# One block for the experts, their overflow, the combine, both norms and the next projection, with the first products split by token halves

### What does this kernel compute?

```python
def rmsnorm(x, g):
    x32 = x.astype(jnp.float32)
    y = x32 * lax.rsqrt(jnp.mean(x32 * x32, axis=-1, keepdims=True) + EPS)
    return (y * g.astype(jnp.float32)).astype(x.dtype)
...
    def expert_step(acc, ws):
        wg, wu, wd, gate_col = ws
        y = (jax.nn.silu(hf @ wg) * (hf @ wu)) @ wd
        return acc + gate_col[:, None] * y, None
    acc0 = jnp.zeros_like(hf)
    out, _ = lax.scan(expert_step, acc0, (w_gate, w_up, w_down, combine.T))
    return out.reshape(bsz, seq, d)
...
                           conv_w[l], a_log[l], dt_bias[l], gdn_norm_g[l], w_out[l])
        h = h + gt1[:, None, :] * mix
        m_in = modulate(rmsnorm(h, norm2_g[l]), sh2, sc2)
        moe = hier_moe(m_in, w_router_grp[l], w_router_exp[l], w_gate[l], w_up[l], w_down[l])
        h = h + gt2[:, None, :] * moe
    return rmsnorm(h, normf_g)
...
        h = rms_norm(x, norm1_g[l])
        z = h @ w_in[l]
        u_pool, u_lru, u_gate = z[..., :o1], z[..., o1:o2], z[..., o2:o3]
        g_a = jax.nn.sigmoid(z[..., o3:o4])
        g_b = jax.nn.sigmoid(z[..., o4:])
...
        h2 = rms_norm(x, norm2_g[l])
        x = x + hier_moe_2(h2, router_group_w[l], router_group_b[l], router_expert_w[l],
                         router_expert_b[l], exp_w_gate[l], exp_w_up[l], exp_w_down[l])
    return rms_norm(x, norm_f_g)
```

### What was edited?

**One block.** `experts` takes a function `tail_of`; `overflow` and the tail no longer open blocks, they hand back one function for each engine, which is run at the end of that engine's list in the experts' block. Their semaphores take the place of the blocks' ends: `listed` says that the overflow count is written, and `complete`, raised by a GpSimd memset behind the overflow loop, that no overflow scatter is left.

```diff
-def experts(nc, m, c):
+def experts(nc, m, c, tail_of):
...
+        tr, xa, xd, sl, hr, htr, hte, ya, yd, own, listed, complete = \
...
+        rest = overflow(nc, m, c, x, ctx)
+        tail = tail_of(nc, m, c, x, ctx)
...
                             load_down(sp, m, c, n + NU, job_of(n + NU))
+                j = max(c.last[n] for n in range(NX) if c.slot(n) == NU - 2)
+                up_done(sp, j)
+                down_done(sp, j)
+                tail.early(sp)
+                rest.sync(sp)
+                tail.sync(sp)
...
                 scatter(NP - 1)
+                rest.gpsimd(pool)
+                tail.gpsimd(pool)
...
+                rest.tensor(pe)
+                tail.tensor(pe)
...
+                rest.scalar(act)
+                tail.scalar(act)
...
-                        st.link(dve.tensor_copy(c.over[:], ovf[:]))
+                        dve.tensor_copy(c.over[:], ovf[:]).then_inc(listed, 1)
```

`moe` loses its two other calls; `project2` is part of the first tail, so that one `clear_semaphores` less runs:

```diff
-        overflow(nc, m, c)
-        combine_and_norm(nc, m, d, c, then_g, next_g, next0, final_out)
+        experts(nc, m, c, tail_of)
...
-        moe(nc, m, d, m1, OUT0, mod(2), mod(4), mod(3), None, d["normf_g"], d["norm1_g2"], IN20)
+        s = second_mixer(m, d)
+        moe(nc, m, m1, OUT0, mod(2), mod(4), mod(3), None, lambda *a: combine_and_project(*a, d, s))
+        merge(nc, m, s)
         clear_semaphores(nc, m.expert_sems)
-        second_mixer(nc, m, d)
-        clear_semaphores(nc, m.phase_sems)
```

859 lines of the change are left out of this document (427 added, 432 removed).

### What does the profiler show before the change?

One profiled execution on the slowest core, in us unless ns is written; L12 is line 12 of the kernel. 1 busy time (PEld: TensorE's weight loads), 2 busy tenths in 40 slices (PEclk: granted clock), 3 DMA queues, 4 the chain that ended last, 5 costly groups with the idle time before them and its releaser, 6 DMA issues. The chain is left out here.

```text
span 1539.1 us, 19003 instructions
## 1 busy us (share of the span) xinstructions
PE 1322.2 (86%) x7634; PEld 614.3 (40%) x7634; DVE 547.7 (36%) x1206; ACT 331.3 (22%) x576; POOL 107.8 (7%) x263
## 2 busy tenths in 40 slices
PE   4999999997985958888179999999999769999990
PEld 1545545774443313332034444443434433333330
DVE  7435844554453212211436982000213421111004
ACT  3442242344111100100234652010001111111111
POOL 3000000000000101110020006000000000110000
PEclk8899999997996979999679999999999869999995
DMA  9931011001534999997631311333144458999974
GB/s 379 426 163 56 28 55 56 3 2 34 240 119 175 376 378 419 422 424 297 255 133 55 109 55 70 117 122 116 55 157 198 171 189 313 417 404 422 388 310 187
DMA packets 41328, 319.11 MB, mean 207 GB/s; under 512 B 7556, under 2 KB 7564, under 8 KB 20376
## 3 DMA queue, kind: packets, MB, share of 16 engines
q1 hardware_dynamic: 33136, 300.52, 48.6%
q0 software_dynamic: 7776, 16.79, 2.9%
q10 hardware_dynamic: 328, 0.57, 0.1%
HBM read 304.75 MB, written 24.64 MB: 214 GB/s over the span
## 5 line engine op out<-in xcount | busy, mean ns | idle before, releaser
L2441 PE MATMUL p_pz<-y_t,store 128*128 128x512 f32 x576 | 252.4, 598 | 2.8 <-PEq L2642 2.8
L2441 PEld LDWEIGHTS p_pz<-y_t,store 128*128 128x128 f32 x576 | 110.4, 192 | 142.3 <-issue 142.3
L1931 PE MATMUL m2x_ps<-store,m2x_xt 128*32 128x512 f32 (+2 forms) x896 | 151.3, 597 | 0.9 <-DVE m2x_xt L2028 0.9
L1931 PE MATMUL m1x_ps<-store,m1x_xt 128*32 128x512 f32 (+2 forms) x656 | 123.0, 631 | 30.6 <-issue 23.5
L1146 PE MATMUL s_ps<-y_t,store 128*128 128x512 f32 x320 | 143.3, 601 | 0.0
L1146 PEld LDWEIGHTS s_ps<-y_t,store 128*128 128x128 f32 x320 | 59.5, 191 | 72.8 <-issue 72.3
L1931 PEld LDWEIGHTS m2x_ps<-store,m2x_xt 128*32 128x32 f32 (+2 forms) x896 | 47.1, 120 | 84.8 <-issue 84.8
L1931 PEld LDWEIGHTS m1x_ps<-store,m1x_xt 128*32 128x32 f32 (+2 forms) x656 | 38.6, 127 | 99.0 <-issue 99.0
L1953 PE MATMUL m2x_ps<-store,m2x_ht 128*32 128x512 f32 (+2 forms) x448 | 76.3, 595 | 1.3 <-issue 0.7
L2034 DVE TENSOR_TENSOR m2x_h<-m2x_hs,m2x_ps 128x256 f32<-128x256 f32 x22 | 9.3, 421 | 186.4 <-ACT m2x_hs L1978 179.4
L1953 PE MATMUL m1x_ps<-store,m1x_ht 128*32 128x512 f32 (+2 forms) x328 | 63.1, 644 | 12.9 <-issue 11.7
(11 more groups left out here) (649 smaller groups left out, 1771.5 us busy)
## 6 DMA issues: line engine op xcount, KB each, us to landing
store<-in_gu SPq DMA_DIRECT2D x54, 2048.0 KB, 13.7
store<-in_dn SPq DMA_DIRECT2D x54, 1024.0 KB, 17.2
store<-in_w_in SPq DMA_DIRECT2D x14, 2048.0 KB, 10.6
store<-in_w_ada SPq DMA_DIRECT2D x12, 2048.0 KB, 18.4
mods<-in_gu SPq DMA_DIRECT2D x10, 2048.0 KB
mods<-in_dn SPq DMA_DIRECT2D x10, 1024.0 KB, 15.2
store<-in_w_out SPq DMA_DIRECT2D x4, 2048.0 KB, 8.1
store<-y_rows SPq DMA_DIRECT2D x8, 1024.0 KB, 10.0
```

Of the source, the lines that this page charges most:

```text
L1931: last = pe.matmul(ps[who, 2 + j % 2, :], xt[:, k, who], w[:, k, :], start=(k == 0), stop=(k == KD - 1))
L2441: last = pe.matmul(pz[:, n % 4, :], w[:, k, j * P:(j + 1) * P], m.a_t[:, k, :], start=(k == 0), stop=(k == KD - 1))
```

### What were the times without the change?

| What | us |
|---|---|
| Median of three runs (1535.28 to 1539.39) | 1536.48 |
| The profiled execution, its own time | 1541.12 |
| Its span, first to last instruction | 1539.1 |
| TensorE busy in it | 1322.2 |
| VectorE busy | 547.7 |
| ScalarE busy | 331.3 |
| GpSimd busy | 107.8 |

### Faster or slower?

Faster: a run takes 1.5% less time than it did.

The changed kernel takes **1513.71 us** (median of 4 runs, 1509.85 to 1515.19), the kernel before 1536.41 beside it (4 runs, 1535.28 to 1539.39): a ratio of 0.9845, 95% interval 0.9822 to 0.9868, 22.7 us less. In a later series it took 1509.43 (6 runs, 1507.11 to 1515.36) against 1536.41, ratio 0.9832 (0.9808 to 0.9857). The profiled execution of the changed kernel took 1515.19 us with a span of 1513.4; before it was 1541.12 and 1539.1.

A forecast was written before the change was run, and what follows sets the result against it. TensorE was taken as the bound, so only its standstill before the second projection and the program's end could give time: 19.55 + 3.5 = 23.0 us off, from the median of 1536.5 to 1513.5, range 1507 to 1521 (some 8 in 10).

The forecast's parts named there:

- Blocks and early loads: First tail: SP waits only for scatters and `complete`, so the first load is issued at 741.7; moved norm rows cost nothing.
- the rival of a late GpSimd: Experts' end, both tails: the memset waits for GpSimd's drain, `complete` 1.4 and 0.9 us later; 1515.8 us; chance 0.14.
- Half-tile load: Head of the tail: first 512 KB of `y_rows` takes 4.4 us; sign: first add 4 to 5 us behind the load.
- First add to half products: First tail: adds, norms, transposes and copies of two tiles let the first short product start about 17.7 us after the add.
- The clock: TensorE's clock reaches full speed 6.0 us behind the first product; the first half product takes 6.4 us.
- Half products and turns: TensorE, products 0 to 3: a half takes 3.44 us at 2.4 GHz, a turn 1.09; all end at T + 50.3.
- exposed loads: Rival, half products: weight loads of 0.19 us stand outside the matmuls and cost 24.3 us; 1537.8, no change; chance 0.03.
- T: The moment VectorE starts its first add in the first tail, forecast at 746.1.
- Continuity: Projection: TensorE is the bound without gaps, so an earlier start of the products is an earlier end of the kernel.
- become the bound: Rival, projection: VectorE's recurrence sets the pace from product 0 on, gain only 13 us; 1523.5; chance 0.07.
- Second tail: End of program: VectorE starts 5.85 us earlier, less a longer chain and 0.34 for a second store issue; net 3.5 us.
- 2.0 is lost: Second tail: VectorE's chain from first add to last norm grows to 19.5 us against 17.54 in the kernel before.

The follow-up runs named there:

- e1: Changed kernel with the experts' block ends put back before each tail, so all engines meet there; early loads stay ahead: median 1512.2 us.
- e4: Changed kernel with the early loads undone: norm rows go out behind the scatter, ahead of y_rows, in both tails: median 1513.5 us.
- e5: Changed kernel with the first tile of y_rows in one 1 MB load instead of two of 512 KB, both tails: median 1512.1 us.
- e14: The changed kernel run once more, unaltered, beside the other kernels: median 1509.4 us.
- e2: Changed kernel with products 0 to 3 not split by token halves; all four turns come first, then whole products: median 1516.8 us.
- e10: Changed kernel with the first tail's two norms taken one after the other, as in the kernel before: median 1524.0 us.
- e6: Changed kernel with the second tail's arithmetic of the kernel before, last tile in one store: median 1508.1 us.

### Why the prediction came out

It said 1513.5 within 1507 to 1521; both medians lie inside. By its own steps:

- **Blocks and early loads: right.** Scatter to load 2.74 us, forecast 2.77. GpSimd's memset came at 739.49, so the rival of a late GpSimd fell. Undone one by one, the parts of the head cost the first add 2.0 us (e1, with 0.3 for the constants), 1.9 (the second block, by the rows of the kernel before), 3.6 (e4) and 1.3 (e5): 8.8, where it came 8.4 earlier.
- **Half-tile load: 0.8 too long.** From issue to first add 3.58 and 3.62, forecast 4.35 and, as a sign, 4 to 5. The rows taken were a norm row's, sent to all partitions: the size fitted, the kind of transfer did not; that this made the difference is not shown by a run. The Trainium skill, page "DMA: Bandwidth & Descriptors", section "Anatomy of one DMA — SWDGE (gpsimd) path", gave an estimate of 3.2; the measured value lies between.
- **First add to half products: 1.0 too short**, 18.68 against 17.7: 0.36 by the add that met a count of GpSimd (bounded, taken at nothing) and 0.72 by the second tile's rows, whose landing the prediction never set against VectorE's need. Without that wait it was 17.83 (e14).
- **The clock: 2.9 us too late.** It rose 3.1 us after the first half product, not 6.0; two halves took 8.5, not 9.84. The size of this term is luck: 3.1 here, 4.1 in the same kernel again, 3.3 in e2, 4.5 in e1, 5.5 in e10, ahead of the products in e5.
- **Half products and turns: right.** 96 instructions in 20.73 us (forecast 20.6), with loads of 0.19 in their shadow: no exposed loads. The Trainium skill's page "TensorE: Matmul & The Clock Gate", section "The mechanism", has loads overlap running matmuls only where the row groups differ, though it also names a background weight buffer; the trace disagrees with that "only" at 256 columns as it did at 128. Gates T + 49.65, forecast T + 50.3, and T was 1.25 earlier.
- **Continuity: right.** From the gates TensorE ran without a wait to `merge`, 240.57 us against 240.51, and VectorE still sat idle 5.07 us at the recurrence's start (8.48 before): it did not become the bound. That the whole stretch to the second scatter agrees to 0.01 (689.10 and 689.09) is chance; the same kernel again took 686.6.
- **Second tail: 4.2 instead of 3.5**: 0.7 by the load, 0.6 by the chain (18.9, not 19.5, though 0.73 of it is a wait that the forecast did not have), less 0.6 by stores that end 4.04 us after the last norm instead of 3.4. The step "2.0 is lost" compared with 17.54, a chain that the new landing of the rows would have made 19.76 (e6): the new arithmetic loses nothing.
- **The sum.** The profiled executions differ by 25.7 us of span (21.0 first tail, 4.2 second, 0.4 ahead of both), 2.7 more than forecast: the errors were the load and the clock, too long, and the way to the half products, too short. The median of the first series is 22.7 lower and that of the second 27.0; the nearness of the first to 1513.5 is partly luck.

### What carries over to other kernels?

When one wait in a chain is cut, look at the next arrival too: here the first tile's earlier landing turned into a wait for the second, and a price taken from the old chain was wrong for that reason. On an engine that works in order, a short copy behind a square that waits can cost as much as the arithmetic one means to save. Compare kernels a few us apart between marks in the trace that lie close around the change, not by whole times.
